# Masking the scores of three key groups: one VectorE operation over two PSUM banks in place of three

**Trace summary.** How to read it: one execution, slowest core, us unless ns; L and a number is a source line. 1 busy time by engine, 2 the same in 40 slices (tenths; PEclk the granted TensorE clock), 3 DMA queues, 4 the chain that set the end, 5 groups by cost and what they waited for, 6 DMA issues and landing times.

```text
span 982.7 us, 13229 instructions; the slowest of 8 cores (980.0 to 982.7 us)
## 1 busy us (share of the span) xinstructions
PE 957.5 (97%) x5008; PEld 831.6 (85%) x5008; DVE 693.2 (71%) x923; ACT 467.8 (48%) x640; POOL 656.6 (67%) x540
## 2 busy tenths in 40 slices
PE   8999999999999999999999999999999999999997
PEld 7687888788788788999999999999877998777763
DVE  6986999999999999999797111267620075699851
ACT  7565446446446446653684000332230334777732
POOL 2058889889889889986996555279465257887400
PEclk9999999999999999999999999999999999999999
DMA  9413112112112112136666222122131213557371
GB/s 255 127 25 98 44 43 80 44 43 79 43 44 79 44 43 80 51 101 198 193 194 200 86 65 65 43 65 91 51 108 65 65 43 105 171 175 217 106 237 42
DMA packets 35519, 96.04 MB, mean 98 GB/s; under 512 B 3584, under 2 KB 12416, under 8 KB 35456
## 3 DMA queue, kind: packets, MB, share of 16 engines
q1 hardware_dynamic: 32144, 86.74, 29.2%
q10 hardware_dynamic: 3312, 8.46, 2.4%
HBM read 88.89 MB, written 6.29 MB: 97 GB/s over the span
## 4 chain that ended last, share of the span: by engine, by line
PE 50%; DVE 28%; POOL 10%; issue 7%; ACT 4%; DMA 1%; SPq 0%; DVEq 0%; ACTq 0%; POOLq 0%
PE psum L775 36%; DVE psum L1767 15%; PE psum L964 7%; POOL part L674 5%; PE psum L1094 3%; POOL W_lo L637 2%; POOL W_lo L640 2%; DVE prob L1951 2%; PE psum L796 1%; DVE W_lo L2033 1%; ACT W_hi L1174 1%; DMA W_raw<-in_w 1%; DVE Y L1771 1%; DVE XN L1648 1%; DVE R L1674 1%
## 5 line engine op out<-in xcount | busy, mean ns | idle before, releaser
L775 PE MATMUL psum<-U,W_hi 128*128 128x512 f32 (+1 forms) x1528 | 375.8, 368 | 7.0 <-DVE glu L1746 2.9
L1767 DVE SCALAR_TENSOR_TENSOR psum<-glu,vecs,psum 128x720 f32<-128x720 f32 x351 | 341.4, 973 | 19.7 <-issue 7.5
L775 PEld LDWEIGHTS psum<-U,W_hi 128*128 128x128 f32 x1528 | 275.2, 188 | 50.7 <-DVE glu L1746 4.3
L640 POOL TENSOR_TENSOR W_lo<-W_raw,W_hi 128x256 fp32r<-128x256 f32 x232 | 208.1, 928 | 52.9 <-ACT W_hi L1174 50.3
L674 POOL TENSOR_TENSOR part<-part,prod 128x720 f32<-128x720 f32 x112 | 195.7, 1747 | 50.8 <-ACT prod L1268 39.4
L775 PE MATMUL psum<-U,W_lo 128*128 128x512 f32 (+1 forms) x764 | 217.8, 366 | 0.0
L775 PEld LDWEIGHTS psum<-U,W_lo 128*128 128x128 f32 x764 | 139.9, 188 | 19.9
L637 POOL TENSOR_TENSOR W_lo<-W_raw,W_hi 128x1024 fp32r<-128x1024 f32 x44 | 105.9, 2409 | 46.3 <-ACT W_hi L1174 46.3
L1268 ACT ACTIVATE prod<-glu,vecs 128x720 f32<-128x720 f32 x112 | 97.5, 891 | 44.2 <-POOL part L674 44.2
L775 PE MATMUL psum<-UK,W_hi 128*128 128x352 f32 x480 | 107.6, 324 | 0.7 <-issue 0.6
L775 PE MATMUL psum<-UK,W_lo 128*128 128x352 f32 x368 | 89.2, 324 | 0.0
(11 more groups left out here) (231 smaller groups left out, 1435.8 us busy)
## 6 DMA issues: line engine op xcount, KB each, us to landing
W_raw<-in_w SPq DMA_DIRECT2D x110, 512.0 KB, 3.5
W<-in_w SPq DMA_DIRECT2D x15, 512.0 KB, 4.9
H<-in_w SPq DMA_DIRECT2D x13, 512.0 KB, 5.1
z_dram<-TMP ACTq DMA_DIRECT2D x15, 352.0 KB, 2.6
XF<-in_xT SPq DMA_DIRECT2D x7, 512.0 KB, 10.0
H<-in_xkT SPq DMA_DIRECT2D x8, 352.0 KB, 6.7
H<-z_dram ACTq DMA_DIRECT2D x4, 352.0 KB, 5.5
H<-z_dram SPq DMA_DIRECT2D x4, 352.0 KB, 3.6
```

The lines of the kernel that those rows point to most:

```text
L640: last = pool.tensor_tensor(lo_of(n)[:, j, :], raw_of(n)[:, j, :], hi_of(n)[:, j, :].bitcast(F32), ALU.subtract)
L775: last = pe.matmul(acc[:, to:to + n_cols], w[:, n % PARTS, cols], xs, start=start and j == 0, stop=stop and j == 2)
L1767: dve.scalar_tensor_tensor(out=CONV, in0=src, scalar=vec(V_CW + c * TAPS + j), in1=CONV, op0=ALU.mult, op1=ALU.add).then_inc(conv_step, 1)
```

**Old kernel.**

| | before |
|---|---|
| median of 3 runs | 985.4 us |
| profiled execution: time | 984.51 us |
| profiled execution: span of the slowest core | 982.7 us |
| spans of the 8 cores | 980.0 to 982.7 us |
| PE busy | 957.5 us (97%) |
| DVE busy | 693.2 us (71%) |
| ACT busy | 467.8 us (48%) |
| POOL busy | 656.6 us (67%) |
| granted TensorE clock | 0.999 to 1.0 of full speed |

**Computes.**

```python
def dilated_attention(q, k, v, span, dil):          # one head group, keys by stride dil
    ...
    s = jnp.einsum('nbqhd,nbkhd->nbhqk', qb, kb).astype(jnp.float32) * (Dh ** -0.5)
    ...
    mask = ((dist >= 0) & (dist <= span))[None] & (key_idx >= 0)[:, None, :]
    s = jnp.where(mask[None, :, None], s, NEG_INF)
    lse = jax.nn.logsumexp(s, axis=-1)
    prob = jnp.exp(s - lse[..., None])
    o = jnp.einsum('nbhqk,nbkhd->nbqhd', prob.astype(v.dtype), vb)
    ...

def mixer_b(u, w_in, q_g, w_out, k_sh, v_sh, pos):
    proj = u @ w_in                                  # queries of three groups, and a gate
    ...
    for g, (window, dil) in enumerate(((128, 1), (512, 4), (2048, 16))):
        q = rope_partial(rmsnorm(q_all[:, :, g], q_g[g]), pos)
        o, lse = dilated_attention(q, k_sh, v_sh, window // dil, dil)
        ...
    wts = jax.nn.softmax(jnp.stack(lses, axis=0), axis=0)
    o = jnp.einsum('gbsh,gbshd->bshd', wts, jnp.stack(outs, axis=0))
    return (o.reshape(B, S, ATTN_WIDTH) * jax.nn.silu(gate)) @ w_out
```

**Modification.** The scores of the three groups lie in one run of 832 PSUM columns: the near ones end at the end of bank 1, and groups 1 and 2 fill bank 2 from its start. VectorE waits for all three matmuls and masks them in one operation with one minimum; the chained minimum over three operations goes. The masks come in the order near, group 1, group 2, a full set of 832 for each class. The probabilities lie in that order too. TensorE waits for the whole masking of the step before ahead of the first score matmul, where each matmul waited for its own group.

```diff
@@ -62,7 +62,6 @@
 G1C, G2C, FARC = G1W // CLASSES, G2W // CLASSES, FAR // CLASSES
 ROWC = P // CLASSES
 MASKS = NEAR + G1C + G2C
-MASKS_A = CLASSES * NEAR + G1C + G2C
 REST = FARC - P
 OPEN = CLASSES * REST
 NEAR_TILES = NEAR // P
@@ -264,13 +263,15 @@
         TMP = tail("TMP", [P, NK], F32)
         glu_at = cursor[0]
         GLU = tail("GLU", [P, NK], F32)
-        masks = tail("masks", [P, MASKS_A], BF16)
+        masks = tail("masks", [P, MASKS], BF16)
         cos = tail("cos", [P, NK], F32)
         sin = tail("sin", [P, NK], F32)
         qcs = tail("qcs", [P, 2 * ROPE], F32)
         qgain = tail("qgain", [P, GROUPS * P], F32)
         u1_lo_at = cursor[0]
         p0 = tail("p0", [P, PK, NK], F32)
+        masks_at = u1_lo_at + KT * P * 4
+        tail("masks_room", [P, (masks_at + MASKS * 2 - cursor[0]) // 4], F32)
         p1 = tail("p1", [P, PK, P], F32)
         r6 = tail("r6", [P, 3, 2 * GROUPS], F32)
         small = tail("small", [P, 16], F32)
@@ -282,8 +283,7 @@
         u1 = at("u1", [P, KT, P], F32, u1_at)
         u1_lo = at("u1_lo", [P, KT, P], F32R, u1_lo_at)
 
-        masks_b = at("masks_b", [P, G1C + G2C], BF16, u1_lo_at + KT * P * 4)
-        assert KT * P * 4 + (G1C + G2C) * 2 <= PK * NK * 4
+        masks_b = at("masks_b", [P, MASKS], BF16, masks_at)
         assert KT * P <= 2 * NK and (KT + 3) * P <= PK * NK
 
 
@@ -388,7 +388,9 @@
         V_BANKS = [ACC[j] + h for j in range(3) for h in range(2)]
 
         QP = (bank(0), bank(6))
-        SC = (psum[:, BANK:BANK + NEAR], psum[:, 2 * BANK:2 * BANK + G1C], psum[:, 3 * BANK:3 * BANK + G2C])
+        SC = psum[:, 2 * BANK - NEAR:2 * BANK - NEAR + MASKS]
+        SC_PARTS = (SC[:, 0:NEAR], SC[:, NEAR:NEAR + G1C], SC[:, NEAR + G1C:MASKS])
+        assert NEAR <= BANK and G1C + G2C <= BANK
         PT = psum[:, 4 * BANK:4 * BANK + BLOCKS_P * P]
 
         PVO = bank(7)[:, 0:2 * P].rearrange("p (c n) -> p c n", c=CLASSES)
@@ -530,7 +532,7 @@
         def v_tile(t):
             return v_many[:, t, :] if t < TILES - 1 else v_last[:, 0, :]
 
-        LOWEST = [[small[:, 4 * b + g:4 * b + g + 1] for g in range(GROUPS)] for b in range(2)]
+        LOWEST = [small[:, b:b + 1] for b in range(2)]
 
         def queries(ap):
             return ap[:, Q0:Q0 + P]
@@ -596,11 +598,11 @@
                 if n == PARTS:
                     sp.dma_start(ident[:, :], ident_in).then_inc(misc_in, 16)
                     sp.dma_start(blk[:, :], blk_in).then_inc(misc_in, 16)
-                    sp.dma_start(masks[:, :], mask_in[:, 0:MASKS_A]).then_inc(misc_in, 16)
+                    sp.dma_start(masks[:, :], mask_in[:, 0:MASKS]).then_inc(misc_in, 16)
                     sp.dma_start(qcs[:, :], qcs_in).then_inc(misc_in, 16)
                     sp.dma_start(qgain[:, :], qgain_in).then_inc(misc_in, 16)
                 if n == B_V:
-                    sp.dma_start(masks_b[:, :], mask_in[:, MASKS_A:MASKS_A + G1C + G2C]).then_inc(mask_b_in, 16)
+                    sp.dma_start(masks_b[:, :], mask_in[:, MASKS:2 * MASKS]).then_inc(mask_b_in, 16)
                 if n == B_V + 3:
 
                     sp.wait_ge(g_sum, KT)
@@ -1029,10 +1031,10 @@
             def scores(s):
                 pair, c = s // 2, s % 2
                 for g, cols in enumerate((slice(FAR, NK), slice(MID + c, OWN, CLASSES), slice(c, OWN, CLASSES))):
-                    if s:
-
-                        pe.wait_ge(sc_masked, (s - 1) * GROUPS + g + 1)
-                    pe.matmul(SC[g], qT[:, pair % 2, c, g, :], keys[:, pair, cols], start=True, stop=True,
+                    if s and g == 0:
+
+                        pe.wait_ge(sc_masked, s)
+                    pe.matmul(SC_PARTS[g], qT[:, pair % 2, c, g, :], keys[:, pair, cols], start=True, stop=True,
                               skip_group_check=True).then_inc(sc_ready, 1)
 
             def turn_probs(s):
@@ -1044,8 +1046,8 @@
                     pe.wait_ge(hq_ready, 1)
 
                 pr = prob[:, s % 2, :]
-                near = OPEN + G2C
-                for block, (at0, n) in enumerate([(near + j * P, P) for j in range(NEAR_TILES)] + [(OPEN, P), (0, OPEN)]):
+                far = OPEN + NEAR + G1C
+                for block, (at0, n) in enumerate([(OPEN + j * P, P) for j in range(NEAR_TILES)] + [(far, P), (0, OPEN)]):
                     last = pe.transpose(PT[0:n, block * P:(block + 1) * P], pr[:, at0:at0 + n], ident[:, :])
                 last.then_inc(pt_ready, 1)
 
@@ -1148,7 +1150,7 @@
                 by_rows(p1[:, k, :], AT1["proj", k], (EMB[:, 0:BANK], EMB[:, BANK:2 * BANK]), k == 0, k == PK - 1)
 
             weigh_values(PAIRS - 1)
-            pe.wait_ge(sc_masked, HEADS * GROUPS)
+            pe.wait_ge(sc_masked, HEADS)
             embed(0)
             rest_out(PAIRS - 1)
             embed(1)
@@ -1529,10 +1531,10 @@
                                    ACT.Copy).then_inc(qt_copied, 1)
 
             def exps(s):
-                act.wait_ge(sc_masked, GROUPS * (s + 1))
+                act.wait_ge(sc_masked, s + 1)
                 if s >= 2:
                     act.wait_ge(l_step, s - 1)
-                low = LOWEST[s % 2][-1]
+                low = LOWEST[s % 2]
                 tables(LOG_EXP)
                 act.activation(prob[:, s % 2, OPEN:], prob[:, s % 2, OPEN:], ACT.Exp, bias=low, scale=-1.0,
                                accum_out=small[:, 8 + s % 2:9 + s % 2]).then_inc(p_exp, 1)
@@ -1940,29 +1942,21 @@
                     dve.wait_ge(pt_ready, s - 1)
                 if s == 1:
                     dve.wait_ge(mask_b_in, 16)
-                far = masks_b[:, :] if c else masks[:, CLASSES * NEAR:MASKS_A]
-                low = 3.0e38
-                for g, (to, n, mask) in enumerate(((G2C, NEAR, masks[:, c * NEAR:(c + 1) * NEAR]),
-                                                   (G2C + NEAR, G1C, far[:, 0:G1C]), (0, G2C, far[:, G1C:G1C + G2C]))):
-                    dve.wait_ge(sc_ready, s * GROUPS + g + 1)
-                    if g:
-                        dve.wait_ge(sc_masked, s * GROUPS + g)
-                    to += OPEN
-                    dve.tensor_tensor_reduce(prob[:, s % 2, to:to + n], SC[g], mask, eps_d[:, 3:4], low, ALU.add,
-                                             ALU.min, LOWEST[s % 2][g]).then_inc(sc_masked, 1)
-                    low = LOWEST[s % 2][g]
+                dve.wait_ge(sc_ready, (s + 1) * GROUPS)
+                dve.tensor_tensor_reduce(prob[:, s % 2, OPEN:], SC, masks_b[:, :] if c else masks[:, :], eps_d[:, 3:4],
+                                         3.0e38, ALU.add, ALU.min, LOWEST[s % 2]).then_inc(sc_masked, 1)
 
             def add_groups(s):
 
-                c, pr, far = s % 2, prob[:, s % 2, :], prob[:, s % 2, OPEN:OPEN + G2C]
+                c, pr, far = s % 2, prob[:, s % 2, :], prob[:, s % 2, OPEN + NEAR + G1C:OPEN + MASKS]
                 dve.wait_ge(p_exp, s + 1)
-                dve.tensor_tensor(far[:, G2C - G1C:G2C], far[:, G2C - G1C:G2C], pr[:, OPEN + G2C + NEAR:OPEN + MASKS],
+                dve.tensor_tensor(far[:, G2C - G1C:G2C], far[:, G2C - G1C:G2C], pr[:, OPEN + NEAR:OPEN + NEAR + G1C],
                                   ALU.add).then_inc(p_step, 1)
                 if s < 2:
                     dve.wait_ge(qt_zero, 3)
                 dve.wait_ge(p_step, s + 1)
                 dve.tensor_copy(pr[:, c:OPEN:CLASSES], far[:, P:FARC]).then_inc(p_sum, 1)
-                near = pr[:, OPEN + G2C + c:OPEN + G2C + OWN - FAR:CLASSES]
+                near = pr[:, OPEN + c:OPEN + OWN - FAR:CLASSES]
                 dve.tensor_tensor(near, near, far[:, FARC:G2C], ALU.add).then_inc(p_sum, 1)
                 dve.reciprocal(linv[:, s % 2:s % 2 + 1], small[:, 8 + s % 2:9 + s % 2]).then_inc(l_step, 1)
                 if s >= 4:
@@ -2150,15 +2144,13 @@
                 cs[1, to] = (np.sin(ang) if part else -np.sin(ang)).T
         qa = ang[Q0:OWN]
         qcs = np.concatenate([np.cos(qa), np.cos(qa), -np.sin(qa), np.sin(qa)], axis=1)
-        near, far = [], []
+        masks = []
         for c in range(CLASSES):
             rows = np.tile(queries[c::CLASSES], 2)
-            for (window, step), reach, to in zip(WINDOWS, (keys[FAR:], keys[MID + c:OWN:CLASSES], keys[c:OWN:CLASSES]),
-                                                 (near, far, far)):
+            for (window, step), reach in zip(WINDOWS, (keys[FAR:], keys[MID + c:OWN:CLASSES], keys[c:OWN:CLASSES])):
                 dist = rows[:, None] - reach[None, :]
                 seen = (dist >= 0) & (dist <= window) & (dist % step == 0) & (reach >= 0)[None, :]
-                to.append(np.where(seen, f(0), f(1e30)))
-        masks = near + far
+                masks.append(np.where(seen, f(0), f(1e30)))
         arrays = {
             "in_xT": features(take(x[0], positions)), "in_xkT": features(take(x[0], keys)),
             "in_p0T": features(take(p[0, 0], keys)), "in_p1T": features(take(p[1, 0], queries)),
```

**Effect.** The edit hardly moved the run time (-0.47%).

| | before | after |
|---|---|---|
| median | 985.4 us | 980.51 us |
| lowest | 983.88 us | 980.19 us |
| span of the slowest core, profiled execution | 982.7 us | 978.4 us |

The ratio of after to before is 0.9953, with a 95% interval of 0.994 to 0.9966: 3.4 to 5.9 us off 985.4. The forecast was 981.2 us, in 978.0 to 985.6. Two of the five runs of the kernel before were slow ones, with one die at a lower clock (1074.16 and 1084.01 us); the ratio leaves them out, and the median of the other three is 985.23 us.

What follows compares the result with a forecast made beforehand. VectorE was taken to set the pace until about 925 us, then TensorE; of 8.6 us of VectorE time saved, TensorE's idle time lets 4 to 5 come off: 985.4 - 4.2 = 981.2 us, range 978.0 to 985.6 us.

Steps and rivals of the forecast that it cites:

- the one operation with its read: One head's masking in the attention stage: 832 columns in one operation take 0.87 + 0.2 + 0.08 = 1.15 us, from 1.93 us.
- The saving: Masking in the attention stage: 0.78 us of VectorE time saved a head, 1.55 us a pair.
- VectorE sets the pace until about 925 us: First two thirds of the attention stage: VectorE busy 11.22 of 12 us; later TensorE is busy 12.00 of 12.
- TensorE's waits for the scaled queries and for VectorE's low weight part: Over five pairs of the attention stage: 4.3 + 2.3 = 6.6 us, part of which overlaps TensorE's own issue time.
- The price of the joined waits: Around the score matmuls: small, since scores are mostly ready before VectorE comes and masking ends before TensorE's next scores.
- TensorE can't follow further: Attention stage before TensorE takes over: only 4 to 5 us come off, though VectorE saves 8.6 us.
- the VectorE time left over: Attention stage, eleven heads: the remaining 4 us of saved VectorE time turn into VectorE waiting for TensorE.
- The way to the other side: Attention stage: joined wait delays each masking by about a matmul, GpSimd's earlier-due weight splits hold TensorE; kernel takes 986.5 us.
- some 8.6 us: VectorE time saved by the single masking operation over the eleven heads before TensorE takes over.
- That cap: Attention stage: TensorE idles 0.76 us in 12 us, about 0.8 us in a pair of 13.2 us, limiting the gain.

**Why the prediction was right, and where a step of it was wrong.**

**The main cause.** The kernel is 4.9 us faster (985.4 to 980.51 us, ratio 0.9953, 0.994 to 0.9966) because VectorE masks a head in 1.06 to 1.09 us in place of 1.93 us, and TensorE waited for what VectorE does behind it. With the new layout and the joined waits kept, but the masking again in three chained operations, the kernel took 985.15 us beside 984.79 us before (1.0006, 0.9996 to 1.0016). So the whole gain needs the single operation.

**What the masking costs.** The forecast put the one operation with its read at 1.15 us, from the growth of the three with their columns: about 1 ns a column, and 0.2 us once. It measured 1.06 to 1.09. The saving was taken as 0.78 us a head and is 0.86.

**Where it acts.** The forecast said that VectorE sets the pace until about 925 us and that TensorE's waits for the scaled queries and for VectorE's low weight part are what comes off. Right: from a pair's even scores to the transposes of the next pair's queries 7.5 to 7.7 us became 6.8 to 7.3, and from those transposes to the next even scores 5.7 us became 5.3. Over the last four pairs with such waits, transposes to transposes, it is 53.01 us before (872.63 to 925.64) and 49.19 us after (872.10 to 921.29): 3.8 of the 4.3 us between the two spans. From there to the end both take 57.1 us. These are the slowest cores; six of the eight cores before took 51.6 to 51.9 us for the four pairs, so on most cores some 2.5 us came off there.

**The price of the joined waits.** VectorE now waits for all three score matmuls, and TensorE for the whole masking of the head before; the forecast called the price small. In the changed kernel VectorE waits 0.3 us for score matmuls between 852 and 922 us. With these joined waits and three masking operations the end of the kernel, behind the four pairs, took 58.1 to 58.3 us on every core in place of 57.1: a price of about 1 us that the single operation hides. No run separates it from the layout, but VectorE's waits for score matmuls in that part were 3.9 us there and 1.9 us in the kernel before.

**The step that failed.** The forecast said that TensorE can't follow further and that the VectorE time left over turns into VectorE waiting for TensorE. It doesn't: over four pairs VectorE idled 4.0 us before, 2.4 of them in the gaps between the chained masking operations, and 1.6 us after, so it waits no longer than it did. Two runs reject TensorE as the only limit. With one eighth of its query projection left out, 0.7 us a pair, the kernel took 980.92 us, as long as without; the transposes stayed 7.11 us behind the even scores, with a wait of 1.10 us for the scaled queries. With three quarters of GpSimd's weight splits in this stage left out it took 976.48 us (0.9917 of the kernel before, 0.9899 to 0.9934), and only there was TensorE busy 48.00 of 48 us.

**What stands in its place.** VectorE's saving over those four pairs is 8 heads of 0.86 us, 6.9 us. 3.8 came off the time. Added up by groups (neighbours overlap a little, so the sums exceed the time that passed), VectorE's operations other than the masking took 41.5 us in about this stretch before and 44.3 us after: 2.8 us were given back by the same operations taking longer. Some 0.3 us stay open. The rows (VectorE from 873.46 to 926.30 us before, from 872.94 to 921.60 us after; busy us, mean ns) show where:

```profile
L1959 DVE TENSOR_TENSOR prob<-prob 128x192 f32<-128x192 f32 x8 | 4.9, 618 | 0.0
...
L1966 DVE TENSOR_TENSOR prob<-prob 128x96 f32<-128x96 f32 x8 | 2.0, 249 | 0.0
...
L2022 DVE TENSOR_TENSOR keys<-keys,shuf 128x704 f32<-128x704 f32 x2 | 1.8, 888 | 0.0
```

```profile
L1953 DVE TENSOR_TENSOR prob<-prob 128x192 f32<-128x192 f32 x8 | 6.4, 805 | 0.0
...
L1960 DVE TENSOR_TENSOR prob<-prob 128x96 f32<-128x96 f32 x8 | 2.5, 318 | 0.0
...
L2016 DVE TENSOR_TENSOR keys<-keys,shuf 128x704 f32<-128x704 f32 x2 | 2.3, 1155 | 0.0
```

The same add of 192 columns went from 618 to 805 ns on average. The layout isn't the reason: with it and three masking operations the add took 619 ns on average, as before the change. GpSimd's weight splits are: with three quarters of them left out no such add took more than 360 ns. They hardly grew (GpSimd was busy 40.1 us over the four pairs before and 41.3 us after); they came to lie elsewhere. Around one even head the two timelines show it, GpSimd's work and VectorE's add, the first operation of the folding of the three groups; first in the kernel before, then in the changed one:

```profile
886.82 10.34 POOL L640 TENSOR_TENSOR W_lo<-W_raw,W_hi 128x256 fp32r<-128x256 f32 x12 [2.88 <-ACT W_hi L1174]
...
897.34 0.35 DVE L1959 TENSOR_TENSOR prob<-prob 128x192 f32<-128x192 f32 x1
...
900.04 3.79 POOL L640 TENSOR_TENSOR W_lo<-H,W_hi 128x256 fp32r<-128x256 f32 x4 [2.88 <-ACT W_hi L1174]
```

```profile
884.52 10.83 POOL L642 TENSOR_TENSOR W_lo<-W_raw,W_hi 128x256 fp32r<-128x256 f32 x12 [1.55 <-ACT W_hi L1176]
...
893.92 0.84 DVE L1953 TENSOR_TENSOR prob<-prob 128x192 f32<-128x192 f32 x1
```

Before, GpSimd stood idle from 897.16 to 900.04 us, waiting for ScalarE's high part, and the add at 897.34 us took 0.35 us. After, GpSimd works until 895.35 us, and the add at 893.92 us takes 0.84 us. From the even scores to the add it was 5.77 us (from 891.57) and is 4.44 us (from 889.48), 0.86 us of it by the masking; GpSimd's block ended 5.59 us after these scores and ends 5.87 us after them. So the fold now starts under it. In all four pairs of the slowest core the even add took 0.35 us before and takes 0.55 to 0.91 us. The way from this add to the start of the scaling of the queries (L1932 before, L1934 after) went from 1.07 us (897.34 to 898.41) to 1.98 us (893.92 to 895.90). The transposes of the queries wait for that scaling, so the 0.9 us lie on the chain.

The page "SBUF — State Buffer" of the Trainium skill (section "Who interferes with whom") says that VectorE and GpSimd share one pair of SBUF ports, that an operation of VectorE with two SBUF inputs, or a copy in a mode with two ports, takes part in it, and that the second to start is blocked until the first ends. The traces agree: the add, with two SBUF inputs, takes 350 to 907 ns in the changed kernel, and the masking, with its one SBUF input, 1084 ns with and without GpSimd's load. The copy of 32 columns stretches too (182 to 609 ns); whether it runs in such a mode no run shows.

**The way to the other side** that was named, weight splits of GpSimd holding TensorE, did not come: TensorE waited 1.3 us for such a part, once, in the changed kernel and in the one with most splits left out. The 986.5 us named for it were worked out from no row and lay outside the forecast's own range. GpSimd got in the way all the same, through VectorE.

**Why the number still held.** The forecast reckoned that 4 to 5 of some 8.6 us would come off, capped by TensorE's idle time of 0.8 us a pair. That cap was too low: with most of GpSimd's splits left out a pair took 11.8 us without a gap on TensorE, 1.4 us less than the 13.2 us before, and the changed kernel at 12.1 to 12.6 us still stands 0.3 to 0.8 us above it. That the stretched operations took back about as much as the forecast had put down to TensorE's limit is luck.

**What to carry to other kernels.**

Fusing operations that each cost a start, a read and a gap pays where another engine waits for the last of them: the first place to read the gain is the part of the loop between two hand-overs from one engine to the other, not the busy share, which here rose because the gaps between the chained operations went. When an engine gets quicker, look at what its next operations will then run beside: operations that stretched beside GpSimd, above all an add that takes from 350 to about 900 ns, took back 2.8 of the 6.9 us that VectorE had saved over four pairs. A cut of work tells about a limit only in the part of the loop where it lies: the same 0.7 us of TensorE's work gave nothing where VectorE was last.

**What the runs showed of the hardware.**

- One VectorE operation reads PSUM across the border of two banks without a price that can be seen: 832 columns took 1.08 us, against an estimate of 1.07 us from operations inside one bank (0.87 us of columns and 0.2 us).
- A copy of 32 columns, 182 ns at its shortest, took up to 609 ns beside GpSimd, an add of 192 columns 350 and up to 907 ns, and VectorE's 256-column quarter of a weight part between 0.42 and 0.99 us: what GpSimd's work added was up to 0.43, 0.56 and 0.57 us, nearly the same for three sizes, so in proportion the smallest operation suffers most. I had expected about 1.0 us to be saved by cutting a weight part of 1.44 us to its quarter; in several pairs it was 0.5 to 0.8 us.
